# Layer 1's input normalization moved from VectorE to ScalarE, feature evictions split 15 to 9, in a new order of layer 0

## The chip, the cores and the metric

The kernel runs on one Trainium2 chip, on all 8 of its cores. Each core runs the same program on its own share of the tokens and nothing is exchanged between cores. The metric is the device time of the slowest core, in microseconds. The engines of a core are TensorE (PE in the profile), VectorE (DVE), ScalarE (ACT), GpSimd (POOL) and SyncE (SP, which here only issues transfers).

## The reference

One inference step of a two-layer backbone of width 1024. Each layer adds a gated mixer of the normalized, modulated input; layer 0 is a mixer of gated recurrences (6 heads or head pairs), layer 1 is a retention (8 heads).

```python
for l in range(DEPTH):                      # DEPTH = 2
    h_c = rms_norm(x_c, norm_w[l]) * (1.0 + sc_c) + sh_c      # the same for h_l, x_l
    if l % 2 == 0:
        out_c, st_a, st_b = even_mixer(h_c, ...)
    else:
        out_c, st_c = odd_mixer(h_c, ...)
    x_c = x_c + g_c * out_c                                   # the same for x_l
y = rms_norm(x, final_norm_w)

def rms_norm(x, w):
    y = xf * lax.rsqrt(jnp.mean(xf * xf, axis=-1, keepdims=True) + EPS)
    return (y * w.astype(jnp.float32)).astype(x.dtype)

def bidir_scan(q, k_pair, v, lg_pair, s0):
    # a chunkwise gated linear scan forward and one backward, outputs summed
    ...
```

A mixer is: projections of h; per head a log gate, its cumulative sum, decayed queries and keys, masked scores, chunk states, outputs; a group norm times a SiLU gate; then an output projection.

## The kernel before

A core holds 1536 tokens as 12 blocks of 128, in three groups q of 4 blocks (q = 2 is blocks 8 to 11). The features of all tokens, `hT`, stay in on-chip memory as bf16 with the feature on the partition.

Layer 0 is written as a table, `ORDER`, with one list of short words for each of four engines. A word is an operation and its indices: `K501` is K of head 5, group 0, direction 1; `J70` is half 0 of block 7. Each engine runs its list in its own order, and waits on semaphores for what a word needs. Nothing else sets the order in layer 0. The words are:

- `h`: features of layer 0: TensorE transposes the normalized input of a group, and ScalarE or VectorE scales, shifts and evicts it to `hT`. `H`: the same for layer 1 (`features1`, `modulate1`).
- `a b q k g y z l v`: projections (L624, L640) and their evictions on ScalarE. `m`, `n`: modulation and gate rows.
- `L` log of the gate on ScalarE, `X` scan on VectorE and two exponentials on ScalarE, `E` ends, `C` keys, `A` gain difference, `B` flagged gain on POOL, `M` decayed query and key on VectorE, `S` scores and their mask, `T` transposed keys, `K` chunk states (TensorE, then a chain of four on VectorE, then POOL), `O` outputs, `R` the group norm's root (ScalarE) and the scaling with it (POOL, L1891).
- `J`: the output projection of a half block (L760) and its product with the gate row on VectorE (L1563). `Y` on VectorE: the sum with the block's input in one of four slots `xin` (L1572). `Y` on ScalarE: the square sum and root of that sum (L1015 to L1019). `N`: the sum times its root, to bf16, on VectorE (L1436). A block's `H` needs `N` of all 4 blocks of its group.
- `W V Q w Z` on POOL: issues of weight loads. `Q` loads layer 0's output weight (L1797), `w` a layer 1 weight (L1896).

Blocks are output in the order 8, 9, 10, 11, 0, 1, ..., 7. Since there are four slots, block 4 takes the slot of block 0: SyncE stores block 0 after its `Y` and loads block 4 into the slot when the store and `N` of block 0 are done (`x1_out`, `x_in`). TensorE writes to 8 PSUM banks in turn: a word waits until the word 8 places ahead of it in its list has been evicted (`bank_free`). Layer 1 follows without a table: its first projection needs all `H` of group 0 and the bank of the last word of the list.

The same multiplication as `N`, on ScalarE, stands in the final norm (L1183).

## Time and profile before

| | us |
|---|---|
| median of 3 runs | 675.05 (672.52 to 675.53) |
| the profiled execution, its own time | 673.07 |
| its span on the slowest core (core 7) | 671.5 |
| spans of all cores | 667.5 to 671.5 |
| busy: TensorE, ScalarE, VectorE, POOL | 600.7, 479.6, 446.0, 244.6 |

The span is the time from the first to the last instruction of the slowest core; busy time is that in which an engine executes. Positions such as 358.01 are microseconds from the span's start. Layer 0's features begin at 46, the output products J at 313 and layer 1 at 378 us.

### The profile page before, as it was taken

The numbers are of one execution on the slowest core, as the hardware profiler recorded it, in microseconds if no ns is written. First come the engines' busy times: TensorE is split into PE (matmuls) and PEld (weight loads), VectorE is DVE, ScalarE is ACT, GpSimd is POOL, SyncE is SP. The second block draws the span as 40 slices with busy tenths as digits, with TensorE's granted clock in tenths as the row PEclk, the third lists the DMA queues.
The fourth block names the chain that finished last, engine by engine and source line by source line (L and its number), as shares of the span: only waits on it lengthen the run. The fifth ranks groups of instructions, "written<-read, shape, count | busy, mean of one in ns | idle before, by whom it ended". The sixth has DMA issues, their size and how long they took to land.

```text
span 671.5 us, 14185 instructions; the slowest of 8 cores (667.5 to 671.5 us)
## 1 busy us (share of the span) xinstructions
PE 600.7 (89%) x4528; PEld 357.8 (53%) x4528; DVE 446.0 (66%) x777; ACT 479.6 (71%) x842; POOL 244.6 (36%) x302
## 2 busy tenths in 40 slices
PE   0139999999999999999998899999999999997994
PEld 0136565666655675554544557564756646454442
DVE  0413667889998898884799624664756556476776
...
GB/s 237 203 167 235 54 50 119 2 118 115 159 60 66 93 56 7 116 111 244 235 249 190 152 70 80 56 70 47 122 60 107 48 57 127 63 89 208 153 169 176
DMA packets 41796, 79.56 MB, mean 118 GB/s; under 512 B 3534, under 2 KB 28778, under 8 KB 38908
## 3 DMA queue, kind: packets, MB, share of 16 engines
...
q8 instruction: 38, 0.62, 0.4%
q14 instruction: 34, 0.28, 0.2%
...
## 4 chain that ended last, share of the span: by engine, by line
PE 62%; ACT 11%; DMA 10%; DVE 8%; issue 6%; POOL 1%; DVEq 0%; ACTq 0%; another core or an unknown queue 0%; POOLq 0%; SPq 0%
PE P L624 18%; DMA mem<-w_v 7%; PE P L808 6%; PE P L760 3%; PE O L624 3%; PE S L624 3%; PE Y L760 2%; PE O L902 2%; PE X L624 2%; PE X L760 2%; DMA mem<-x 1%; PE S L880 1%; PE Y L868 1%; PE O L905 1%; PE O L640 1%
## 5 line engine op out<-in xcount | busy, mean ns | idle before, releaser
L624 PE MATMUL P<-hT,mem 128*128 128x512 bf16 x736 | 173.1, 383 | 3.7 <-ACT mem L1219 2.0
L624 PEld LDWEIGHTS P<-hT,mem 128*128 128x128 bf16 x736 | 70.8, 98 | 84.2 <-issue 10.7
L1921 POOL TENSOR_TENSOR mem<-mem 128x512 bf16<-128x512 f32 x24 | 27.7, 1156 | 139.8 <-ACT mem L1258 133.4
L1478 DVE TENSOR_TENSOR_SCAN mem<-consts_sb,mem 128x516 f32<-128x516 f32 x36 | 50.0, 1388 | 4.1 <-DVE mem L1476 0.5
L1818 POOL TENSOR_TENSOR xe<-mem,zero 128x8 f32<-128x8 f32 x36 | 11.2, 320 | 113.0 <-DVE mem L1478 111.0
L1640 DVE TENSOR_TENSOR mem<-P,mem 128x512 bf16<-128x512 f32 x32 | 21.9, 684 | 41.1 <-PE P L624 41.1
L808 PE MATMUL P<-mem,hT 128*128 128x256 bf16 x384 | 45.4, 273 | 0.2 <-DVE mem L1643 0.2
L1662 DVE TENSOR_TENSOR mem<-S,mem 128x512 bf16<-128x512 f32 x48 | 32.8, 685 | 14.0 <-PE S L880 14.0
L624 PE MATMUL S<-hT,mem 128*128 128x512 bf16 x176 | 40.8, 379 | 0.0
L808 PEld LDWEIGHTS P<-mem,hT 128*128 128x128 bf16 x384 | 37.5, 98 | 5.3 <-issue 0.5
L1891 POOL TENSOR_TENSOR ogT<-ogT,mem 128x512 bf16<-128x512 bf16 x24 | 29.6, 1235 | 27.8 <-ACT mem L1169 22.9
L1654 DVE TENSOR_TENSOR mem<-X,mem 128x512 bf16<-128x512 f32 x32 | 22.1, 692 | 23.6 <-PE X L831 23.4
L760 PE MATMUL P<-mem,ogT 128*128 128x512 bf16 x144 | 34.3, 386 | 0.0
L1912 POOL TENSOR_TENSOR mem<-mem 128x1024 bf16<-128x1024 bf16 x16 | 34.0, 2152 | 0.1
L1874 POOL TENSOR_TENSOR mem<-mem 128x512 bf16<-128x512 f32 x24 | 26.5, 1108 | 20.4 <-DVE mem L1533 20.4
L624 PE MATMUL O<-hT,mem 128*128 128x512 bf16 x144 | 33.7, 379 | 0.2 <-ACT mem L1084 0.2
L1234 ACT ACTIVATE mem<-Y,wtok 128x512 bf16<-128x512 f32 x32 | 20.3, 685 | 16.7 <-PE Y L848 16.7
L578 PE MATMUL O<-scondT,mem 128*128 128x6 bf16 x160 | 5.0, 173 | 29.7 <-DMA mem<-ada_w 29.7
L1248 ACT ACTIVATE mem<-O 128x512 bf16<-128x512 f32 x24 | 14.2, 591 | 23.5 <-PE S L916 16.0
L1695 DVE SCALAR_TENSOR_TENSOR ogT<-O,colsA,mem 128x512 bf16<-128x512 f32 x24 | 18.0, 749 | 19.1 <-POOL mem L1921 19.1
L1211 ACT CAST mem<-P 128x512 bf16<-128x512 f32 x24 | 14.1, 587 | 23.2 <-PE P L808 23.2
L1499 DVE SCALAR_TENSOR_TENSOR mem<-mem 128x512 bf16<-128x512 f32 x36 | 25.5, 709 | 6.7 <-ACT mem L1132 2.9
...
## 6 DMA issues: line engine op xcount, KB each, us to landing
...
```

The source lines that it names most:

```text
L624: mm = eng.matmul(bank[:, :], lhsT=W[:, kc, c0:c0 + 128], rhs=hT[:, kc, tok0:tok0 + 512], start=kc == 0, stop=kc == 7)
L760: mm = eng.matmul(bank[:, :], lhsT=ogT[:, ch, b * 128:(b + 1) * 128], rhs=Wo[hf][:, ch, :], start=ch == 0, stop=ch == 7)
L808: mm = eng.matmul(bank[:, j * 256:(j + 1) * 256], lhsT=hT[:, kc, (b0 + j) * 128:(b0 + j + 1) * 128], rhs=Wv1[g % 2][:, kc, :], start=kc == ...
L1478: eng.tensor_tensor_scan(out=lx[d][q], data0=starts, data1=lx[d][q], initial=0.0, op0=ALU.mult, op1=ALU.add if (d == 0) == (p < 4) else AL ...
L1499: eng.scalar_tensor_tensor(out=qt[d][q], in0=Ep[ix % 2], scalar=BIG, in1=qr[q], op0=ALU.min, op1=ALU.mult)
L1640: eng.tensor_tensor(out=xbf1[i % 2], in0=bank[:, :], in1=sinb[:, c:c + 512], op=ALU.mult).then_inc(*d_t2.up(key))
L1654: eng.tensor_tensor(out=dst, in0=RB[:, :], in1=t1_t, op=ALU.add).then_inc(*d_q.up(key))
L1662: eng.tensor_tensor(out=P1[n % 4].rearrange("p a t -> p (a t)"), in0=S[n % 2][:, :], in1=Dm[h % 2].rearrange("p a t -> p (a t)"), op=ALU.m ...
L1874: eng.tensor_tensor(out=Sn1[d][:, b0:b0 + 4, :], in0=U1[d][:, b0 + d:b0 + d + 4, :], in1=ge1[:, 8 * d + b0:8 * d + b0 + 4].unsqueeze(2).to ...
L1891: eng.tensor_tensor(out=og, in0=og, in1=rr[Ra.index(e) % 2], op=ALU.mult).then_inc(*g_r.up(e))
L1912: eng.tensor_tensor(out=qd[d].rearrange("p (s t) -> p s t", t=256), in0=q1[h % 2][:, 0:1024].rearrange("p (s t) -> p s t", t=256), in1=Er[ ...
L1921: eng.tensor_tensor(out=rs1, in0=r1[n % 2], in1=gates(h)[:, p * 512:(p + 1) * 512], op=ALU.mult).then_inc(*g_w.up((h, p)))
```

## The change

`N` runs on ScalarE as an activation with a scale, with a semaphore line of its own. Of the 24 evictions `H`, VectorE has 15 and ScalarE 9, where each had 12, and the split no longer goes by even and odd feature chunks. The order tables of all four engines are new. SyncE gets one wait, for POOL's last `E`, ahead of the load of layer 1's constants.

```diff
 ORDER = {
     "PE": """
-        h22 h26 h25 h20 h00 h27 h02 h21 h23 h04 h24 h07 h03 h05 h01 h06 a02 v05 b00 ...
+        h01 h02 h03 h05 h06 h00 h27 h22 h21 h07 h24 h04 h25 h23 h26 h20 b00 a00 v00 ...
...
+        a_x1 = line("act_normed1", [e[1] for e in seq("ACT", "N")])
...
-        d_n = line("dve_norm", [(0, b) for b in first_blocks] + [({"c": 0, "N": 1}[e[0]], e[1]) for e in plan["DVE"] if e[0] in "cN"])
+        d_n = line("dve_norm", [(0, b) for b in first_blocks] + [(0, e[1]) for e in seq("DVE", "c")])
...
             if e[0] in "hH":
-                return (a_h if e[2] % 2 == 0 else d_h).at(({"h": 0, "H": 1}[e[0]],) + e[1:])
+                k = ({"h": 0, "H": 1}[e[0]],) + e[1:]
+                return (a_h if k in a_h.pos else d_h).at(k)
...
                 for j in range(4):
-                    pe.wait_ge(*d_n.at((1, q * 4 + j)))
+                    pe.wait_ge(*a_x1.at(q * 4 + j))
...
+            def normed1(e):
+                b = e[1]
+                i = last_blocks.index(b)
+                act.wait_ge(*a_n.at((1, b, "r")))
+                if 1 <= i < 4:
+                    act.wait_ge(*p_k0.end())
+                    act.wait_ge(*p_s0.end())
+                    act.wait_ge(*p_t0.end())
+                elif i:
+                    act.wait_ge(*p_o0.end())
+                else:
+                    act.wait_ge(*d_m0.end())
+                eng.activation(out=xn1[i], in_=xin[i % 4], func=AF.Copy, scale=stat[:, 12 + b:13 + b]).then_inc(*a_x1.up(b))
...
-            def normed1(e):
-                b = e[1]
-                i = last_blocks.index(b)
-                dve.wait_ge(*(a_n.at((1, b, "r"))))
...
-                eng.tensor_scalar(out=xn1[i], in0=xin[i % 4], scalar1=stat[:, 12 + b:13 + b], scalar2=None, op0=ALU.mult).then_inc(*d_n.up((1, b)))
...
                     sp.wait_ge(*st_x1[i % 4].at(last_blocks[i - 4]))
-                    sp.wait_ge(*d_n.at((1, last_blocks[i - 4])))
+                    sp.wait_ge(*a_x1.at(last_blocks[i - 4]))
...
                     for b in last_blocks[0:4]:
                         x_in(b)
+                    sp.wait_ge(*g_x.end())
                     eng.dma_start(out=c1[:, :], in_=c1_d[:, :]).then_inc(*ld_c1.up("c"))
```

The tables are told here by the instructions that they make. First VectorE's queue at the end of layer 0, before the change, from the sum of block 4 to that of block 7 (L1563 evicts a J product, L1572 is a sum, L1436 is N, L1442 is an H):

```order
L1572 TENSOR_TENSOR mem<-mem 128x1024
L1563 TENSOR_TENSOR mem<-P0,mem 128x512
L1436 TENSOR_SCALAR mem<-mem,stat 128x1024
L1442 TENSOR_SCALAR hT<-S0,A_l,modT 128x512
L1442 TENSOR_SCALAR hT<-P1,A_l,modT 128x512
L1563 TENSOR_TENSOR mem<-X,mem 128x512
L1572 TENSOR_TENSOR mem<-mem 128x1024
L1436 TENSOR_SCALAR mem<-mem,stat 128x1024
L1563 TENSOR_TENSOR mem<-Y,mem 128x512
L1563 TENSOR_TENSOR mem<-P0,mem 128x512
L1572 TENSOR_TENSOR mem<-mem 128x1024
```

These begin with the sum of block 5; the sum of block 4 and two J evictions stand ahead of them. The same place after the change (L1567 evicts, L1576 is a sum, L1446 is an H):

```order
L1576 TENSOR_TENSOR mem<-mem 128x1024
L1446 TENSOR_SCALAR hT<-Y,A_l,modT 128x512
L1446 TENSOR_SCALAR hT<-O1,A_l,modT 128x512
L1567 TENSOR_TENSOR mem<-P0,mem 128x512
L1446 TENSOR_SCALAR hT<-P1,A_l,modT 128x512
L1567 TENSOR_TENSOR mem<-S0,mem 128x512
L1576 TENSOR_TENSOR mem<-mem 128x1024
L1567 TENSOR_TENSOR mem<-X,mem 128x512
L1446 TENSOR_SCALAR hT<-Y,A_l,modT 128x512
L1567 TENSOR_TENSOR mem<-P0,mem 128x512
L1576 TENSOR_TENSOR mem<-mem 128x1024
```

The two N are gone and four H stand there instead of two. After the last of these rows VectorE has ten more H, the last one on bank P0, where it had eight H and two N.

Second, ScalarE's last rows in layer 0 before the change, from the statistics of block 7 (L1015 to L1019) on; L1052 is an H:

```order
L1015 ACTIVATE mem,stat<-mem 128x1024
L1017 ACTIVATE stat<-stat,cst_t 128x1
L1019 ACTIVATE stat<-stat 128x1
L1052 ACTIVATE hT<-X,modT,A_l 128x512
L1052 ACTIVATE hT<-O1,modT,A_l 128x512
L1052 ACTIVATE hT<-Y,modT,A_l 128x512
L1052 ACTIVATE hT<-O0,modT,A_l 128x512
L1052 ACTIVATE hT<-S1,modT,A_l 128x512
L1052 ACTIVATE hT<-P0,modT,A_l 128x512
L1052 ACTIVATE hT<-X,modT,A_l 128x512
```

And after it, from the H and the N of block 6 on (L1185 is N, L1054 is an H):

```order
L1054 ACTIVATE hT<-O0,modT,A_l 128x512
L1185 ACTIVATE mem<-mem,stat 128x1024
L1017 ACTIVATE mem,stat<-mem 128x1024
L1019 ACTIVATE stat<-stat,cst_t 128x1
L1021 ACTIVATE stat<-stat 128x1
L1185 ACTIVATE mem<-mem,stat 128x1024
L1054 ACTIVATE hT<-P0,modT,A_l 128x512
L1054 ACTIVATE hT<-X,modT,A_l 128x512
L1054 ACTIVATE hT<-Y,modT,A_l 128x512
L1054 ACTIVATE hT<-S0,modT,A_l 128x512
L1054 ACTIVATE hT<-Y,modT,A_l 128x512
L1054 ACTIVATE hT<-S1,modT,A_l 128x512
```

N now follows its block's statistics in the same queue, and one H fewer follows.

Third, POOL's queue at the end of the heads, before the change. L1797 is the issue of the second output weight, L1844 to L1847 the gain difference of head 5, L1853 its flagged gain, L1891 an R, L1896 a layer 1 weight load, L1874 a K:

```order
L1844 TENSOR_TENSOR mem<-xe_0 128x8
L1845 TENSOR_TENSOR mem<-xe_1 128x8
L1846 TENSOR_TENSOR mem<-xe_0,zero 128x4
L1847 TENSOR_TENSOR mem<-xe_1,zero 128x4
L1797 DMA mem<-w_o 128x4096
L1891 TENSOR_TENSOR ogT<-ogT,mem 128x512
L1853 TENSOR_TENSOR mem<-mem,gmul 128x16
L1891 TENSOR_TENSOR ogT<-ogT,mem 128x512 x2
L1874 TENSOR_TENSOR mem<-mem 128x512
L1896 DMA mem<-w_h 128x3072
```

And after it (L1801 is the output weight, L1822 an E, L1848 to L1851 the gain difference, L1857 the gain, L1895 an R, L1900 the loads):

```order
L1801 DMA mem<-w_o 128x4096
L1895 TENSOR_TENSOR ogT<-ogT,mem 128x512
L1822 TENSOR_TENSOR xe_1<-mem,zero 128x8
L1848 TENSOR_TENSOR mem<-xe_0 128x8
L1849 TENSOR_TENSOR mem<-xe_1 128x8
L1850 TENSOR_TENSOR mem<-xe_0,zero 128x4
L1851 TENSOR_TENSOR mem<-xe_1,zero 128x4
L1895 TENSOR_TENSOR ogT<-ogT,mem 128x512 x3
L1857 TENSOR_TENSOR mem<-mem,gmul 128x16
L1900 DMA mem<-w_h 128x3072 x2
L1895 TENSOR_TENSOR ogT<-ogT,mem 128x512 x2
```

The gain difference has moved behind the output weight's issue, and both layer 1 loads ahead of the last two R rows shown.

## Rows read from the trace of the kernel before

**Rows 1.** Busy time by stretch: us; PE, PEld, DVE, ACT, POOL busy (count), granted clock, DMA

```profile
46.00:113.00 67.00, 65.15 (x503) 40.68 (x501) 39.84 (x63) 61.32 (x91) 15.34 (x28) 1.00 0.60 119
113.00:297.00 184.00, 180.42 (x1665) 113.80 (x1664) 159.91 (x282) 166.67 (x277) 103.68 (x163) 1.00 0.40 81
297.00:313.00 16.00, 15.00 (x128) 7.80 (x127) 10.53 (x22) 11.48 (x21) 10.42 (x17) 0.82 0.87 237
313.00:346.00 33.00, 33.00 (x183) 15.73 (x183) 23.38 (x33) 17.47 (x36) 9.79 (x9) 0.93 0.86 224
346.00:366.00 20.00, 19.46 (x114) 9.68 (x113) 18.77 (x25) 10.27 (x23) 1.90 (x2) 1.00 0.84 244
366.00:378.00 12.00, 7.04 (x66) 6.33 (x65) 11.71 (x17) 9.44 (x17) 0.77 (x2) 0.62 0.27 92
378.00:671.50 293.50, 275.90 (x1768) 159.50 (x1766) 173.65 (x308) 187.84 (x348) 91.64 (x62) 0.98 0.44 102
```

**Rows 2.** Timeline of POOL and TensorE, end of the heads: start us, us, what [idle before]

```profile
305.63 1.16 POOL L1891 TENSOR_TENSOR ogT<-ogT,mem 128x512 bf16<-128x512 bf16 x1 [1.35 <-ACT mem L1169]
307.73 0.59 POOL L1896 DMA_DIRECT2D mem<-w_h  x1
...
307.83 0.64 PE L705 MATMUL P<-mem 128*64 128x128 bf16 x8 [1.00 <-ACT mem L1149]
312.88 3.59 PE L760 MATMUL Y<-mem,ogT 128*128 128x512 bf16 x8
318.89 1.89 PE L760 MATMUL O<-mem,ogT 128*128 128x512 bf16 x8
```

**Rows 3.** The chain of waits, in order of time: start us, us, what

```profile
342.22 5.73 DMA y<-mem
348.07 9.84 DMA mem<-x
```

**Rows 4.** Timeline of VectorE, blocks 0 and 4 to 7

```profile
339.40 0.74 DVE L1436 TENSOR_SCALAR mem<-mem,stat 128x1024 bf16<-128x1024 f32 x1
340.06 0.69 DVE L1563 TENSOR_TENSOR mem<-P,mem 128x512 f32<-128x512 f32 x1
340.92 1.23 DVE L1572 TENSOR_TENSOR mem<-mem 128x1024 f32<-128x1024 f32 x1 [0.17 <-DVE mem L1563]
...
358.01 1.23 DVE L1572 TENSOR_TENSOR mem<-mem 128x1024 f32<-128x1024 f32 x1 [0.33 <-DMA mem<-x]
...
363.39 0.81 DVE L1442 TENSOR_SCALAR hT<-S,A_l,modT 128x512 bf16<-128x512 f32 x1
364.11 0.81 DVE L1442 TENSOR_SCALAR hT<-P,A_l,modT 128x512 bf16<-128x512 f32 x1
...
368.95 1.23 DVE L1572 TENSOR_TENSOR mem<-mem 128x1024 f32<-128x1024 f32 x1 [0.17 <-DVE mem L1563]
...
372.21 0.75 DVE L1436 TENSOR_SCALAR mem<-mem,stat 128x1024 bf16<-128x1024 f32 x1
```

**Rows 5.** Timeline of ScalarE in the crossing

```profile
370.27 1.06 ACT L1015 ACTIVATE mem<-mem 128x1024 bf16<-128x1024 f32 x1
...
376.78 0.78 ACT L1052 ACTIVATE hT<-P,modT,A_l 128x512 bf16<-128x512 f32 x1 [0.50 <-PE P L596]
```

**Rows 6.** Timeline of TensorE, J products and the crossing

```profile
336.97 3.62 PE L760 MATMUL P<-mem,ogT 128*128 128x512 bf16 x16
...
364.22 1.89 PE L760 MATMUL P<-mem,ogT 128*128 128x512 bf16 x8
...
373.11 0.59 PE L596 MATMUL P<-identb,mem 128*128 128x128 bf16 x4 [0.73 <-DVE mem L1436]
...
377.81 5.91 PE L624 MATMUL P<-hT,mem 128*128 128x512 bf16 x16 [1.13 <-ACT hT L1052]
```

**Rows 7.** Groups from 313 to 378, N on VectorE: count, busy us, mean ns

```profile
L1436 DVE TENSOR_SCALAR mem<-mem,stat 128x1024 bf16<-128x1024 f32 x12 | 10.6, 881 | 1.4 <-ACT stat L1019 1.4
```

**Rows 8.** Groups of ScalarE from 600 us on, the final norm's multiplication

```profile
L1183 ACT ACTIVATE hT<-hT,stat 128x1024 f32<-128x1024 f32 x6 | 6.9, 1152 | 0.6
```

More of the change, by code:

```diff
@@ new lines @@
+        q02 S0000 q01 v01 S0010 a01 v10 v03 T000 b11 l40 S0110 m10 T011 T001 a10 v02 K000 a11 q10 g010 T021 g000 T010 K011 K001 a12 S0210 m11 b12 K010 T020
+        q12 l41 O000 S0200 S0100 g110 R000 q11 K020 O010 b21 K021 T100 a20 q21 a21 S1000 T110 S1110 R010 S1100 v11 T111 O020 g210 b20 a22 K100 S1200 K110 g120
+        g200 T121 K111 q20 T101 b22 v14 v15 K121 T120 K101 v12 S1210 v13 S1010 O110 K120 R020 a31 q22 O100 a30 m12 S2110 T210 O120 v20 T200 S2100 g220 b31
+        S2000 S2010 R100 T211 T201 K200 b30 R110 g320 K210 q30 a32 K211 b32 T221 S2210 K201 v25 K221 m13 S2200 v21 R120 T220 q32 O200 K220 q31 T300 O210 g300
@@ new lines @@
+        g310 k40 S3010 S3110 S3000 y40 z41 z40 v24 T311 O220 K300 v22 R200 K311 q41 T301 g420 g400 g410 K301 T310 T320 k41 K320 z42 k42 v23 T321 K310 q40
+        S3200 S3210 S3100 y42 K321 R210 y41 O300 z51 q42 R220 O310 O320 T400 g421 v30 T411 v35 S4111 v31 S4001 k50 y50 S4000 S4110 S4010 y52 S4011 K400 v34
+        R300 T420 K411 v33 y51 R310 k52 T421 T401 q52 K420 k51 K401 S4101 S4200 T410 q50 S4211 z50 K421 S4201 z52 K410 S4100 S4210 R320 O400 g411 g401 O421
+        O420 O410 O411 g500 q51 T521 O401 m04 T520 S5201 R420 v32 g501 K521 K520 R411 S5210 g521 S5211 g520 g510 g511 S5010 S5200 S5111 T511 R410 m05 S5110
@@ new lines @@
+        K420 X520 S4101 K401 S4200 S4211 K421 S4201 K410 S4210 S4100 X521 X501 M521 O400 M520 O420 O410 O421 X511 O411 S5201 m04 O401 X510 K521 M511 X500 M501
+        S5210 S5211 K520 S5010 S5200 M500 S5111 S5110 m05 O521 M510 O520 S5000 S5001 K511 S5011 K501 K500 J81 S5100 J80 K510 Y8 O501 J90 S5101 J91 Y9 O510
+        O500 Ja0 Ja1 Ya Jb0 Jb1 Yb J01 J00 O511 Y0 J10 J11 Y1 J20 J21 Y2 H21 J30 J31 Y3 J41 J40 Y4 J50 J51 Y5 H07 H01 J61 H24 J60 Y6 J71 H04 J70 Y7 H02 H25
+        H27 H05 H22 H14 H17 H12 H11 H15
@@ L146 @@
+        B20 C221 E300 R020 R100 C300 K200 K210 C311 W4 K211 A22 K201 C310 E301 C301 E311 E310 E320 K221 K220 E321 R120 A30 B30 A32 R110 C320 C321 E411 K311
+        Z04 R200 E401 K300 K320 W5 K301 K310 K321 E410 R220 E421 E400 E420 A40 A42 R210 B40 K400 R300 E520 K411 K401 K421 K420 K410 E511 R320 Z05 E521 A52
+        R310 Q0 E500 R420 E510 K520 K521 Q1 R411 E501 A50 R410 R421 R521 B50 w1 w0 R520 R400 K511 K501 K500 K510 R401 R501 R500 R511 R510
     """,
```

67 lines of the change are left out of this document (23 added, 44 removed).

## Prediction, made before the changed kernel ran

> **What bounds the kernel now.** I read the table by stage first [rows 1]. From 46 us, when layer 0's first features are made, to 366 us, when its last output product ends, TensorE is busy for all but about 7.0 us of 320 (1.85, 3.58, 1.00, 0 and 0.54 in the five stretches). So layer 0 is TensorE-bound almost everywhere, although ScalarE (61.3 of 67, then 166.7 of 184) and VectorE (159.9 of 184) are close behind. The order changes no product, so in layer 0 it can only return those 7 us, what the lower clock costs, or what it adds. The one stretch of another kind is the crossing into layer 1, 366 to 378 us: TensorE is busy 7.0 of 12 us, VectorE 11.7. Layer 1 behind it has no table of orders and is 293.5 us of the span that the change cannot touch except at its start.
>
> The clock is the second thing. It falls from 2.4 to 1.2 GHz twice: the granted clock is 0.82 in 297 to 313 and 0.93 in the next 33 us, together 16 x 0.18 + 33 x 0.07 = 5.2 us of lost clock, and 0.62 in the crossing [rows 1]. The first fall is visible on the products: TensorE waits 1.00 us before row 307.83, the J product at 312.88 takes 3.59 us, the one at 318.89 takes 1.89 [rows 2].
>
> Third, the chain of waits through the crossing. It does not run through TensorE but through a buffer: Y of block 0 at 340.9, its store of 5.73 us, the load of block 4 into the same slot, 9.84 us, then Y of block 4 at 358.01 [rows 3, 4]. From there VectorE's queue sets the pace: Y of block 7 at 368.95, ScalarE's statistics from 370.27, N of block 7 at 372.21 [rows 4, 5], the first feature product that needs it at 373.11, and layer 1's first projection at 377.81, which waited for the last eviction on its bank, ScalarE's at 376.78 [rows 5, 6].
>
> **The change, part by part.**
>
> *Twelve normalizations N go from VectorE to ScalarE.* On VectorE one takes 0.88 us in the mean [rows 7]; undisturbed it holds the queue 0.66 us (339.40 to 340.06) [rows 4]. On ScalarE the same operation at the same width exists in the final norm: 1.15 us [rows 8]. So 12 x 1.15 = 13.8 us are added to ScalarE, three evictions H (0.78 us, the row at 376.78 [rows 5]) leave it, -2.3, net +11.5. ScalarE is busy 17.5 + 10.3 + 9.4 = 37.2 of the 65 us from 313 to 378 [rows 1]; with 48.7 of 65 it still has room, and the free time hides the price, except in the last link. VectorE loses 12 x 0.88 = 10.6 and gains 3 x 0.72 = 2.2 us (363.39 to 364.11 is one H) [rows 4].
>
> The Trainium skill speaks against this part: "ScalarE: Activation LUTs", section "Rules for kernel authors", says that a multiplication belongs on VectorE and not on ScalarE. The rows agree on the price of one (0.88 against 1.15 us), and by that rule the twelve would cost 3.3 us more in sum than they save. I do not follow it for the time, because in this stretch VectorE is the engine waited for and ScalarE is not.
>
> *VectorE's queue between Y of block 4 and Y of block 7.* Before, that distance is 368.95 - 358.01 = 10.94 us, and holds six J evictions, two N and two H. After, by the order, it holds six J, no N and four H: 10.94 - 2 x 0.66 + 2 x 0.72 = 11.06. Nothing is gained in this window; the moved evictions fill the room.
>
> *When Y of block 4 starts.* It waits for the load, and the load for the store of block 0. From Y of block 0 to Y of block 4 are 17.09 us [rows 3, 4], all transfer. So what counts is how much sooner Y of block 0 comes. Its second product ends at about 336.97 + 3.62 / 2 = 338.8 [rows 6]; VectorE took it only at 340.06 because of the N ahead, and Y followed 0.86 us later. Now the N is gone, but one gated eviction (O of head 5) stands between product and Y. I put Y at 338.9 + 0.86 + about 0.6 for that eviction = 340.35, 0.55 us sooner. Then Y of block 4 is at 357.45 and Y of block 7 at 368.5, ending near 369.7, against 370.2.
>
> *The last link.* ScalarE's statistics take 372.21 - 370.27 = 1.94 us to the start of N. The N then takes 1.15 instead of 0.75 us: +0.40 on the path. With Y and N of block 6 and an H ahead of it, ScalarE is free at about 369.9, and the first product behind N starts at 369.9 + 1.94 + 1.15 + 0.15 = 373.1, as now. From there to layer 1's first projection took 4.70 us (373.11 to 377.81). Now 5 of the last 8 H are VectorE's and the very last bank is freed by VectorE; at 0.72 us each they are about as long as the slow products, so I take 4.5 us: 377.6. Gain 0.2 us. Bounds: if the load comes as now and ScalarE lags, a loss of 0.6; if the transfers shrink because the loads of blocks 1 to 3 are issued some 2 us sooner (they waited for N), the sum of block 7 follows its own product (J ends near 366.1, the sum was at 368.95 instead of about 367), which gives 2 us [rows 4, 6]. The loads and the store of block 0 do overlap now, so I take 0.9, inside the bounds.
>
> *The rest of the order.* The number of changes between ScalarE's two function sets is 38 in both orders, so table loads cost the same. The start gains nothing: the first unit can begin a little sooner, but the third input block's features wait for a transfer as before. A new wait of the SyncE queue (all ends E of layer 0 before the load of the layer 1 constants) has behind it the first states, the rope tables, two state stores and the block stores; the last E stands far ahead of the J products and I cost it at 0, hidden behind the wait for VectorE's last M that is already there. Stalls in the 251 us of heads cannot be read from an order; before they are 5.4 us. I take the same, with 0 and 9 as bounds.
>
> *Where the order looks tighter.* In POOL's queue the last E, the gain difference of head 5 and so the scaled gain now stand behind the issue of the second output weight, which waits for the last head's last unit; and both w_h loads now stand ahead of the last R of blocks 8 to 11, instead of behind it: in the trace that R is at 305.63 and the first such load at 307.73 [rows 2]. Two issues of 0.59 us plus the later start make that R about 1.5 us too late for the first J product. Before, TensorE stalls 1.0 us at the same place [rows 2]. Net: a loss of 0.5 us.
>
> **Sum.** Gain at the crossing 0.9, loss at the first J product 0.5, start 0, middle 0: a gain of 0.4 us. The profiled execution had 673.07 us with a span of 671.5; it becomes 672.7. The median of the runs shown is 675.05, which is 2.0 above it, so the forecast is 674.6 us. A measurement of this kernel can tell about 0.5% (3.4 us) from no change.
>
> **The rivals.**
>
> *A: the clock holds.* If the tail of layer 0's heads is denser, TensorE does not go below 2.4 GHz at 307 us and gets back up to the 5.2 us computed above, or the middle's 5.4 us of stalls shrink to 1 or 2. For it: the fall began right at a 1.00 us wait [rows 2]. Against it: the same kinds of short products precede it in both orders. Time: 674.6 - 5.2 = 669.4. [...] Chance 0.28.
>
> *B: slower, by POOL's late gain.* The gain of head 5 comes late, VectorE's four chains of K start late, and the O product of blocks 0 to 3 that follows the third J waits as well as the first J. Price: a stall of 1.5 us grows to 3 us, and each such wait lets the clock stay at 1.2 GHz for one J longer (3.59 - 1.89 = 1.7 us each, two of them): 1.5 us more stall and 3.4 us of clock, 4.9 us over the forecast, 679.5. It decides once the gain is over 2 us later than now against the first J product. Chance 0.20, with the middle's stalls growing to 9 us included.
>
> *C: ScalarE becomes what the crossing waits for.* The 13.8 us fall where its queue is late, and each Y waits behind an N. Time: the loss of 0.6 above instead of the gain of 0.9, so 676.1, within no change. Chance 0.07.
>
> **Numbers.** Forecast case 0.45, C 0.07, A 0.28, B 0.20. Faster by over 0.5% (under 671.7) comes from A: 0.28. Slower by over 0.5% (over 678.4) from most of B: 0.18; the rest is no change: 0.54. The range takes in A and most of B: 669.0 to 679.0. The likeliest case's own range, from 2 us gained at the crossing to 0.6 lost there, with the 0.5 us at J, is 673.0 to 676.2.
>
> **What would show it.** Right: Y of block 4 waits for its load and starts 0.3 to 1 us sooner; N on ScalarE takes 1.1 to 1.2 us; VectorE idles a little from 346 to 366; the first layer 1 projection starts 0 to 2 us sooner relative to the last J; layer 1's length is unchanged. Wrong: total TensorE idle before the last J far from 7 us, a granted clock in the first J products of 1.0, or a wait of several us for POOL's gain or R there.

## The result, and the profile after

| | before | after |
|---|---|---|
| median | 674.69 us (672.52 to 675.53, 4 runs) | 680.18 us (679.57 to 680.80, 4 runs) |
| ratio | | 1.0089, 95% interval 1.0067 to 1.0112: 0.9% slower |
| the profiled execution, its own time | 673.07 us | 680.53 us |
| span of the slowest core | 671.5 us (core 7) | 679.0 us (core 5) |

The forecast was 674.6 us with a range to 679.0: the time lies outside it. In a few executions, of whatever kernel, the cores of one die show a lower granted clock and the time is 4 to 14% longer; ratios and their intervals leave those out. To see where the loss went, I cut each core's span at four places that can be read in any of the traces: layer 0's first projection, the first J product, the end of the last J, and layer 1's first projection. Medians over the eight cores, in us (stalls are TensorE's waits of over 0.15 us between the first projection and the first J product, the wait of that J itself left out):

| | start | heads | stalls in them | J | crossing | layer 1 to the end |
|---|---|---|---|---|---|---|
| before | 54.1 | 259.7 | 5.5 | 53.1 | 10.3 | 291.7 |
| after | 54.6 | 264.2 | 9.3 | 53.5 | 11.9 | 293.1 |

The slowest cores of the two executions give the same picture: start +1.7, heads 259.8 to 264.1 (+4.3), J +0.2, crossing 11.7 to 11.9 (+0.2), layer 1 +0.9, together the 7.5 us between the spans. (The medians of all executions differ by less, 5.5 us.) So the largest part lies in the heads, far from N and its evictions. The table by stage of after (columns as in [rows 1]; the stretches are moved to the same places of the program):

```profile
46.00:113.00 67.00, 64.44 (x543) 41.40 (x544) 40.27 (x62) 59.93 (x91) 13.07 (x29) 1.00 0.64 121
113.00:302.00 189.00, 181.04 (x1594) 112.69 (x1593) 163.81 (x279) 164.88 (x272) 97.38 (x157) 0.99 0.40 78
302.00:319.00 17.00, 16.78 (x143) 8.80 (x142) 11.11 (x17) 15.08 (x27) 12.80 (x20) 0.81 0.73 198
319.00:352.00 33.00, 33.00 (x206) 16.00 (x206) 24.14 (x37) 21.00 (x39) 12.14 (x10) 0.94 0.91 248
352.00:372.40 20.40, 20.40 (x119) 10.12 (x118) 14.75 (x19) 15.34 (x29) 1.76 (x2) 1.00 0.81 234
372.40:384.40 12.00, 5.03 (x66) 4.25 (x64) 11.48 (x16) 11.20 (x20) 0.91 (x2) 0.85 0.28 92
```

In the second stretch TensorE is idle for 8.0 of 189 us where it was idle for 3.6 of 184 [rows 1], and the granted clock there is 0.99 instead of 1.00. VectorE's busy time grew by 3.9 us in it although it has no more instructions (279 against 282); that is the lead. The fall of the clock at the first J (0.81, 0.94) is as before.

TensorE's longest waits in the heads of after, from its timeline on core 5 (start, us, what, idle before and who ended it):

```profile
124.13 0.38 PE L745 MATMUL O<-mem,onesb 128*128 128x512 bf16 x1 [3.06 <-ACT mem L1160]
156.07 1.14 PE L642 MATMUL O<-mem,hT 128*128 128x256 bf16 x9 [1.55 <-DVE mem L1537]
174.47 0.28 PE L689 MATMUL O<-mem 128*128 128x64 bf16 x4 [0.81 <-DVE ogT L1554]
```

Behind the first stands ScalarE, which waited 3.15 us for VectorE's scan X; and the scan took 3.90 us. These are ScalarE's row, VectorE's, and GpSimd's in the same time (L1878 and L1887 are K and its ends, L1829 a C, L1822 an E):

```profile
118.23 3.90 DVE L1482 TENSOR_TENSOR_SCAN mem<-consts_sb,mem 128x516 f32<-128x516 f32 x1
122.21 0.63 ACT L1133 ACTIVATE mem<-mem 128x512 f32<-128x512 f32 x1 [3.15 <-DVE mem L1482]
118.25 1.05 POOL L1878 TENSOR_TENSOR mem<-mem 128x512 bf16<-128x512 f32 x1
119.25 1.05 POOL L1887 TENSOR_TENSOR mem<-mem 128x512 f32<-128x512 f32 x1
120.28 0.76 POOL L1829 TENSOR_SCALAR mem<-mem,lbt 128x512 f32<-128x512 f32 x1
122.27 0.20 POOL L1822 TENSOR_TENSOR xe<-mem,zero 128x8 f32<-128x8 f32 x1 [1.24 <-DVE mem L1482]
```

A scan with nothing beside it takes 1.23 us. GpSimd's C ends at 121.04, the scan at 122.13: it looks as if the scan stood still through three GpSimd instructions and did its 1.23 us when they were over. The one that precedes TensorE's second wait is alike: 3.56 us from 150.76, while GpSimd issues a weight load, scales an R and writes a K, up to 153.23:

```profile
150.76 3.56 DVE L1482 TENSOR_TENSOR_SCAN mem<-consts_sb,mem 128x516 f32<-128x516 f32 x1
150.43 0.60 POOL L1793 DMA_DIRECT2D mem<-w_h  x1
151.06 1.17 POOL L1895 TENSOR_TENSOR ogT<-ogT,mem 128x512 bf16<-128x512 bf16 x1
152.19 1.04 POOL L1878 TENSOR_TENSOR mem<-mem 128x512 bf16<-128x512 f32 x1
```

This is no accident of one core: the three longest scans of after take 3.89 to 3.90, 3.56 to 3.58 and 2.84 to 2.85 us on all eight cores, and the two longest of before 2.47 to 2.48 and 2.60 to 2.61 us. Adding up what scans, M, N and sums took over their undisturbed time on core 5 in layer 0, I find about 12.2 us in 18 instructions before and 17.9 us in 18 after, each beside a GpSimd instruction. The groups of VectorE from 60 to 300 us show it (count, busy us, mean ns); before (core 7), then after (core 5), the scan and the second instruction of M:

```profile
L1478 DVE TENSOR_TENSOR_SCAN mem<-consts_sb,mem 128x516 f32<-128x516 f32 x36 | 50.0, 1388 | 4.1 <-DVE mem L1476 0.5
L1500 DVE SCALAR_TENSOR_TENSOR mem<-mem 128x512 bf16<-128x512 f32 x36 | 28.4, 789 | 0.0
```

```profile
L1482 DVE TENSOR_TENSOR_SCAN mem<-consts_sb,mem 128x516 f32<-128x516 f32 x36 | 53.0, 1472 | 3.7
L1504 DVE SCALAR_TENSOR_TENSOR mem<-mem 128x512 bf16<-128x512 f32 x34 | 29.9, 880 | 0.0
```

The wait costs twice on some cores. After the 3.06 us of idleness TensorE's projection at 124.34 takes 3.21 us where such a one takes 1.89; the granted clock from 118 to 134 us is 0.89 on core 5, as on cores 0, 1 and 6 (1.8 us lost on each), 0.79 on core 4, and 1.00 on cores 2, 3 and 7, with the same wait of 3.05 to 3.06 us on all eight.

At the first J product, where the prediction expected a wait for R, seven cores wait for 0.34 us at most. Core 3 waits 1.44 us, for an R that stands behind the two issues of layer 1 weights (L1900), as forecast:

```profile
314.29 1.13 POOL L1900 DMA_DIRECT2D mem<-w_h  x2
315.42 2.31 POOL L1895 TENSOR_TENSOR ogT<-ogT,mem 128x512 bf16<-128x512 bf16 x2
316.76 5.30 PE L762 MATMUL S<-mem,ogT 128*128 128x512 bf16 x16 [1.44 <-POOL ogT L1895]
```

Core 3 is the only one whose clock had not fallen yet: the fall comes at 317.0 us there and at 310.0 to 314.4 on the others, which therefore reach the product later. All runs below with the heads of after show the same pair. Of their 72 cores, after's own eight included, 23 lost at most 0.5 us of clock in the last 10 us ahead of the first J, and these wait there for 1.44 to 1.82 us (17 for R, 6 for VectorE's chain of K); the other 49 lost 2.2 us or more and wait for 0.34 us at most. With the heads of before the clock falls on every core and the first J waits on none. So the late R is real, and it seems that most cores do not meet it because the lower clock has made them late themselves.

The crossing of after, core 5. VectorE's sums Y of block 0, 4 and 7 (rows answering to [rows 4]):

```profile
347.62 1.22 DVE L1576 TENSOR_TENSOR mem<-mem 128x1024 f32<-128x1024 f32 x1
364.34 1.23 DVE L1576 TENSOR_TENSOR mem<-mem 128x1024 f32<-128x1024 f32 x1 [2.15 <-DMA mem<-x]
375.39 1.23 DVE L1576 TENSOR_TENSOR mem<-mem 128x1024 f32<-128x1024 f32 x1 [0.17 <-DVE mem L1567]
```

ScalarE's statistics and N of block 7, VectorE's last eviction, and TensorE's first product behind N and layer 1's first projection (answering to [rows 5, 6]):

```profile
376.71 1.06 ACT L1017 ACTIVATE mem<-mem 128x1024 bf16<-128x1024 f32 x1
378.63 1.15 ACT L1185 ACTIVATE mem<-mem,stat 128x1024 bf16<-128x1024 f32 x1
383.31 0.80 DVE L1446 TENSOR_SCALAR hT<-P,A_l,modT 128x512 bf16<-128x512 f32 x1
379.93 0.38 PE L598 MATMUL P<-identb,mem 128*128 128x128 bf16 x4 [2.36 <-ACT mem L1185]
384.36 5.19 PE L626 MATMUL P<-hT,mem 128*128 128x512 bf16 x16 [1.41 <-DVE hT L1446]
```

The prediction read this place on the slowest core of before, where 4.70 us pass from the first product behind N to the first projection [rows 6]. On core 5 of the same execution it is 3.26 us (the whole crossing is 11.7 us on that slowest core, and 10.2 to 10.5 on the seven others):

```profile
373.93 0.38 PE L596 MATMUL P<-identb,mem 128*128 128x128 bf16 x4 [0.74 <-DVE mem L1436]
377.19 3.61 PE L624 MATMUL P<-hT,mem 128*128 128x512 bf16 x16 [1.29 <-ACT hT L1052]
```

### The profile page after: what moved, and what is told of

It is laid out like the page before. It is cut to its first block, busy times and chain, and to the rows that moved or that the text cites. A ratio compares the mean times of both kernels' runs of the same rounds, so it can differ in the third digit from the quotient of the medians.

```text
span 679.0 us, 14133 instructions; the slowest of 8 cores (674.5 to 679.0 us)
## 1 busy us (share of the span) xinstructions
PE 601.7 (89%) x4528; PEld 356.7 (53%) x4528; DVE 447.6 (66%) x768; ACT 489.5 (72%) x851; POOL 240.6 (35%) x302
## 3 DMA queue, kind: packets, MB, share of 16 engines
q1 hardware_dynamic: 34316, 38.50, 17.9%
## 4 chain that ended last, share of the span: by engine, by line
PE 67%; DVE 11%; issue 7%; DMA 6%; ACT 6%; DVEq 0%; POOL 0%; ACTq 0%; another core or an unknown queue 0%; POOLq 0%
PE P L626 19%; DMA mem<-ada_w 6%; PE P L810 6%; PE P L762 4%; PE O L626 3%; PE X L762 2%; PE Y L762 2%; PE O L642 2%; DVE mem L1537 2%; PE O L904 2%; PE S L762 2%; PE S L626 2%; DVE mem L1504 2%; PE Y L626 2%; DVE mem L1503 2%
## 5 line engine op out<-in xcount | busy, mean ns | idle before, releaser
L1482 DVE TENSOR_TENSOR_SCAN mem<-consts_sb,mem 128x516 f32<-128x516 f32 x36 | 53.0, 1472 | 3.7
L1895 POOL TENSOR_TENSOR ogT<-ogT,mem 128x512 bf16<-128x512 bf16 x24 | 29.6, 1234 | 22.0 <-ACT mem L1171 22.0
L762 PE MATMUL P<-mem,ogT 128*128 128x512 bf16 x152 | 35.7, 382 | 0.0
L626 PE MATMUL O<-hT,mem 128*128 128x512 bf16 x152 | 35.4, 379 | 0.0
L1878 POOL TENSOR_TENSOR mem<-mem 128x512 bf16<-128x512 f32 x24 | 26.8, 1119 | 18.2 <-DVE mem L1537 18.1
L1503 DVE SCALAR_TENSOR_TENSOR mem<-mem 128x512 bf16<-128x512 f32 x36 | 28.0, 778 | 7.1 <-ACT mem L1091 3.0
L1504 DVE SCALAR_TENSOR_TENSOR mem<-mem 128x512 bf16<-128x512 f32 x36 | 31.3, 869 | 0.0
L1822 POOL TENSOR_TENSOR xe<-mem,zero 128x8 f32<-128x8 f32 x36 | 11.8, 339 | 53.9 <-DVE mem L1482 53.6
## 6 DMA issues: line engine op xcount, KB each, us to landing
mem<-ada_w POOLq DMA_DIRECT2D x12, 1024.0 KB, 10.5
mem<-w_h POOLq DMA_DIRECT2D x6, 1024.0 KB, 10.2
```

Source lines behind the costliest of these rows:

```text
L626: mm = eng.matmul(bank[:, :], lhsT=W[:, kc, c0:c0 + 128], rhs=hT[:, kc, tok0:tok0 + 512], start=kc == 0, stop=kc == 7)
L762: mm = eng.matmul(bank[:, :], lhsT=ogT[:, ch, b * 128:(b + 1) * 128], rhs=Wo[hf][:, ch, :], start=ch == 0, stop=ch == 7)
L1482: eng.tensor_tensor_scan(out=lx[d][q], data0=starts, data1=lx[d][q], initial=0.0, op0=ALU.mult, op1=ALU.add if (d == 0) == (p < 4) else AL ...
L1503: eng.scalar_tensor_tensor(out=qt[d][q], in0=Ep[ix % 2], scalar=BIG, in1=qr[q], op0=ALU.min, op1=ALU.mult)
L1504: eng.scalar_tensor_tensor(out=kt[i % 3], in0=Em[ix % 2], scalar=BIG, in1=kr[d if p < 4 else 0][q], op0=ALU.min, op1=ALU.mult).then_inc(*d ...
L1878: eng.tensor_tensor(out=Sn1[d][:, b0:b0 + 4, :], in0=U1[d][:, b0 + d:b0 + d + 4, :], in1=ge1[:, 8 * d + b0:8 * d + b0 + 4].unsqueeze(2).to ...
```

## The experiments

Theory A: the loss is made in the heads by the new order, in which VectorE's scans and products M meet GpSimd's instructions; the crossing adds a little. Theory B: it is made by N on ScalarE and the crossing. Theory C, later: the heads' stalls come from the order, whatever GpSimd does. All ratios are to the kernel before, run on the same chip in the same session. The medians by stage (as above; stalls are those in the heads):

| | ratio (95%) | heads | stalls | J | crossing | layer 1 |
|---|---|---|---|---|---|---|
| e1 | 1.0028 (1.0013 to 1.0043) | 260.4 | 6.2 | 53.0 | 12.8 | 292.5 |
| e2 | 1.0011 (0.9995 to 1.0026) | 260.4 | 6.5 | 53.2 | 10.8 | 291.7 |
| e3 | 1.0088 (1.0068 to 1.0107) | 264.6 | 9.0 | 53.8 | 10.2 | 293.3 |
| e4 | 1.0005 (0.9990 to 1.0020) | 257.2 | 4.4 | 53.3 | 11.9 | 293.1 |
| e5 | 0.9937 (0.9914 to 0.9959) | 255.8 | 1.8 | 52.2 | 10.3 | 291.5 |
| e6 | 1.0054 (1.0026 to 1.0083) | 260.0 | 7.3 | 54.2 | 12.0 | 292.2 |
| e7 | 1.0044 (1.0031 to 1.0056) | 259.8 | 7.1 | 54.4 | 11.9 | 292.9 |
| e8 | 1.0023 (1.0004 to 1.0043) | 261.4 | 7.0 | 52.8 | 10.5 | 292.2 |
| e9 | 1.0029 (1.0017 to 1.0042) | 260.0 | 6.7 | 54.1 | 11.9 | 291.2 |
| e10 | 1.0040 (1.0023 to 1.0057) | 260.0 | 6.7 | 54.9 | 10.7 | 293.3 |
| e11 | 1.0037 (1.0023 to 1.0051) | 259.4 | 6.7 | 54.1 | 12.3 | 292.3 |
| e12 | 1.0017 (1.0003 to 1.0032) | 260.5 | 6.1 | 52.9 | 11.4 | 291.3 |
| e13 | 1.0039 (1.0026 to 1.0052) | 259.6 | 7.0 | 54.1 | 12.1 | 291.6 |
| e14 | 0.9983 (0.9964 to 1.0002) | 259.4 | 4.8 | 52.3 | 10.3 | 291.8 |

### Which part of the change loses the time

**e1: N alone moved.**

```diff
 ACT, order of before
-... H00 H24 Y5 Y6 H26 H22 Y7 H04 H06 H02 ...
+... H00 N4 H24 Y5 N5 Y6 H26 N6 H22 Y7 N7 H04 H06 H02 ...
 DVE, order of before
-... H07 H01 J61 Y6 N5 J70 J71 Y7 N6 H03 H27 N7 H21 ...
+... H07 H01 J61 Y6 J70 J71 Y7 H03 H27 H21 ...
```

> The order of before in every list, H split 12 to 12 as before; only the twelve N are taken out of VectorE's list and stand in ScalarE's, each right behind its block's statistics. Theory A (the loss of 5.5 us is made in the heads by the new order, where VectorE's instructions are held up by GpSimd's, and the crossing adds a little): the heads stay at 259.7 us from first projection to first J with TensorE stalls of about 5.5 us, the crossing (last J to layer 1's first projection) goes from 10.3 to 11 to 12 us because ScalarE now has 12 H and the N, and the time is 675 to 677 us. Theory B (the loss comes with N on ScalarE and its crossing): most of the 5.5 us is already here, 678 to 681 us.

677.2 against 675.48 us. The heads are within 0.7 us of before's; the crossing is 2.6 us longer. With twelve H left on it ScalarE is what the crossing waits for: its statistics of block 7 start at 373.10 on core 5 though the sum ended at 370.86, since those of block 6, an H, an N and another H stand ahead, and VectorE idles 1.91 us for the products behind N.

```profile
373.10 1.05 ACT L1018 ACTIVATE mem<-mem 128x1024 bf16<-128x1024 f32 x1
375.01 1.15 ACT L1186 ACTIVATE mem<-mem,stat 128x1024 bf16<-128x1024 f32 x1
377.00 0.81 DVE L1447 TENSOR_SCALAR hT<-P,A_l,modT 128x512 bf16<-128x512 f32 x1 [1.91 <-PE P L599]
```

**e2 and e3: the two orders spliced at J01.**

```diff
 e2: each list up to J01 (PE), n00 (ACT), J00 (DVE), R501 (POOL)
-from after
+from before, with N8 and N9 in ACT's
 and from there on as in after
 e3: each list up to the same places as in after, with N8, N9 and Na in DVE's,
-and from there on as in after
+and from there on as in before
```

> All words up to J01 in the order of before, from there on the order of after with N on ScalarE and H 15 to 9. Theory A: the heads are those of before (259.7 us, stalls 5.5), J and crossing those of after (53.5 and 11.9 us): 675.5 to 677.5 us. Theory B: 679 to 681 us.

> All words up to J01 in the order of after, from there on the order of before, N on VectorE and H 12 to 12 (and the wait for GpSimd's last E on SyncE, without which the load of layer 1's constants would not be safe). Theory A: the heads take 264.2 us with stalls of about 9 us, the crossing 10.3 us as before: 678.5 to 680 us. Theory B: 674 to 676 us.

676.07 and 681.1 against 675.48 us. e3, which has no N on ScalarE and the old split, has the whole loss (1.0088, after itself 1.0089); e2, which has the whole change of work and the old heads, has 1.0011, not told from no change. Theory B has fallen. e1 against e2 also shows what the split of 15 to 9, with its order, is good for: with N on ScalarE it takes 2 us off the crossing.

### What the heads' order does

**e4, e5: GpSimd's K made small, in after and in before.** The values of 120 of 128 columns of each head's chunk states are left out from head 1 on, and head 0's states are multiplied by zero.

```diff
+                w = 8 if p else 128
-                eng.tensor_tensor(out=Sn1[d][:, b0:b0 + 4, :], in0=U1[d][:, b0 + d:b0 + d + 4, :],
+                eng.tensor_tensor(out=Sn1[d][:, b0:b0 + 4, 0:w], in0=U1[d][:, b0 + d:b0 + d + 4, 0:w],
```

> The order of after; GpSimd's chunk states K and their ends write 8 of 128 value columns in heads 1 to 5 (the rest of the states stays zero, which head 0 sets), so 60 of its 1.1 us instructions shrink to about 0.25 us while every word, wait and order stays. C and R keep their size. Theory A (VectorE's scans and decays are held while GpSimd's tensor instructions run, and the new order lets them meet): the stretched time of VectorE in layer 0 falls from 18 to some 8 to 10 us, TensorE's stalls in the heads from 9.3 to 6 to 7.5 us, the heads from 264.2 to 261 to 262.5. Theory C (the stalls come from the order itself, whatever GpSimd does): heads stay at 263.5 to 264.2.

> The same reduction in the kernel before, as the control. Theory A: the heads gain less than after does, 0 to 1 us (259 to 259.7), so that the gap of 4.5 us between the two orders shrinks to 1.5 to 3 us. Theory C: both gain alike and the gap stays at 4.5 us.

674.37 and 668.52 against 673.74 us. After's heads lose 7.0 us, before's 3.9, so the gap of 4.5 us between the orders shrinks to 1.4. The stretched time of VectorE on core 5 falls from 17.9 to 8.0 and from 12.2 to 3.8 us. I had expected less from both: also the kernel before spends some 4 us in this way. The mean of the scans, e4 and e5:

```profile
L1482 DVE TENSOR_TENSOR_SCAN mem<-consts_sb,mem 128x516 f32<-128x516 f32 x36 | 48.8, 1356 | 3.7
```

```profile
L1478 DVE TENSOR_TENSOR_SCAN mem<-consts_sb,mem 128x516 f32<-128x516 f32 x36 | 46.9, 1302 | 4.1 <-DVE mem L1476 0.5
```

Theory C cannot make the gap shrink. Nor is it the clock: e5 lost 3.5 us of clock in the heads where before lost 3.1. But the edit also makes GpSimd's own results earlier, so these two do not by themselves say which order it is that loses; e7 does. Head 0 keeps its size in both, and with it the scan of 3.90 us and TensorE's longest wait, near 124: both still stand in e4, the wait with 3.05 to 3.06 us on all cores.

**e6: GpSimd's keys C made small, in after.** The keys of 504 of 512 columns stay unscaled.

```diff
-eng.tensor_scalar(out=kr[d][q], in0=kr[d][q], ...
+eng.tensor_scalar(out=kr[d][q][:, 0:8], in0=kr[d][q][:, 0:8], ...
```

> The order of after; GpSimd's keys C work on 8 of 512 columns (the keys of the other columns stay unscaled), 24 instructions of 0.8 us shrink to about 0.25. Theory A: the scan that took 3.90 us at 118 takes about 3.4, the heads gain 0.3 to 1 us. Theory C: 264.2 us as before.

678.93 against 673.74 us. The scan that took 3.90 takes 3.16 us, shorter by about the 0.76 of the C behind which it stood. The heads are 4.2 us shorter, more than the 0.3 to 1 expected; 2.0 of it are stalls, and the clock of 0.89 on core 5 from 118 to 134 us is 1.00 here. TensorE's wait behind that scan is 1.23 us instead of 3.06. The time alone would not tell this run from after (interval 1.0026 to 1.0083); the trace does.

**e7: two pairs of neighbours exchanged on VectorE.** Nothing is left out and no other list is touched.

```diff
 DVE
-... K001 S0210 m11 K010 X110 S0100 M100 ...
+... K001 S0210 m11 X110 K010 S0100 M100 ...
-... O020 K100 S1200 X210 K110 X201 K111 ...
+... O020 K100 S1200 K110 X210 X201 K111 ...
```

> The order of after with two pairs of neighbours exchanged on VectorE and nothing else: the scan X110 ahead of the chain K010 (so that it starts before GpSimd's run of K, ends and C, which held it for 2.67 us), and the chain K110 ahead of the scan X210 (so that TensorE's bank is free before the scan is held). No work is left out. Theory A (the new order's loss is scans that meet GpSimd's instructions): the scan X110 takes 1.23 to 1.5 us, TensorE's stalls of 3.06 us at 124 and 1.55 us at 156 go or fall below 1 us, and the heads fall from 264.2 to 260.5 to 262.5 us; the time from 0.9 percent above before to 0.3 to 0.6 percent. Theory C (the stalls are spread over the order and these two are chance): the heads stay at 263.5 to 264.5 us.

678.72 against 675.62 us: 1.0044 where after has 1.0089, and the heads at 259.75 instead of 264.18 us, all of what the new order had lost in the heads and 0.75 better than I had expected at best. This is the experiment that decides where the heads' loss comes from. In the time it takes back half of the loss (0.45 of 0.89%); the start (55.3 against 54.1 us), J, crossing and layer 1 stay 1.1 to 1.7 us each above before's medians in this execution. The scan X110 and what follows it, VectorE and GpSimd, core 5:

```profile
116.81 1.23 DVE L1482 TENSOR_TENSOR_SCAN mem<-consts_sb,mem 128x516 f32<-128x516 f32 x1
117.96 1.68 DVE L1537 SCALAR_TENSOR_TENSOR mem<-mem,O 128x128 f32<-128x128 f32 x4
...
121.30 1.52 DVE L1504 SCALAR_TENSOR_TENSOR mem<-mem 128x512 bf16<-128x512 f32 x1
```

```profile
116.83 2.04 POOL L1887 TENSOR_TENSOR mem<-mem 128x512 f32<-128x512 f32 x1
118.82 0.60 POOL L1798 DMA_DIRECT2D mem<-w_v  x1
119.79 1.03 POOL L1878 TENSOR_TENSOR mem<-mem 128x512 bf16<-128x512 f32 x1 [0.37 <-DVE mem L1537]
120.80 1.48 POOL L1887 TENSOR_TENSOR mem<-mem 128x512 f32<-128x512 f32 x1
```

Now the scan starts 0.02 us ahead of GpSimd's instruction and takes 1.23 us, and it is GpSimd's that is held, 2.04 instead of 1.04 us, where nobody waits for it. The scan ends 4.09 us sooner, at 118.04; 1.42 of it is the exchange itself, as the chain K010 no longer stands ahead, and 2.67 is the hold that is gone. ScalarE's exponentials are there 3 us sooner, TensorE's wait of 3.06 us is gone, and from 118 to 134 us the engine is busy for 15.54 instead of 12.94 us at a clock of 1.00. The wait at 156 did not vanish: it is 1.84 us for ScalarE, at 154.18. Stalls fell by 2.2 us; the other half of the 4.4 is not in the waits but in TensorE's own time, of which 1.8 us is clock on a core such as core 5.

**e8, e14: the same applied to before.** Three pairs, then the two of them that were good.

```diff
 DVE, order of before
-... S2110 S2000 X300 S2100 ...       (e8 only)
+... S2110 X300 S2000 S2100 ...       (e8 only)
-... S2010 K201 X311 S2210 ...
+... S2010 X311 K201 S2210 ...
-... S3010 K311 M310 X411 ...
+... S3010 M310 K311 X411 ...
```

> A candidate: the kernel before with three pairs exchanged on VectorE, so that the scan X300 stands ahead of S2000, the scan X311 ahead of K201, and the product M310 ahead of K311; these three were stretched by 1.2, 0.6 and 0.8 us, and TensorE waited 0.77, 0.62 and 1.21 us behind them. Theory A: heads 258.5 to 259.5 us instead of 259.7, the time 0 to 1.5 us under before. If the meetings only move to the next instruction: 259.5 to 260.5, no change.

> A candidate: e8 without its swap of S2000 and X300, which made TensorE wait 2.23 us for the bank of S2000. Left are the scan X311 ahead of K201 and M310 ahead of K311, behind whose places TensorE waited 0.62 and 1.21 us in the kernel before and 0 and 0.97 in e8. Heads 259 to 260 us, the time 0 to 1 us under before.

e8: 677.35 against 675.62 us. X300 was not ready at its new place, was still held for 1.25 us, and S2000 behind it freed its bank late, so that TensorE waited 2.23 us:

```profile
173.54 0.42 DVE L1476 TENSOR_REDUCE mem<-mem 128x4 f32<-128x256 f32 x1 [0.66 <-ACT mem L1116]
174.07 2.47 DVE L1478 TENSOR_TENSOR_SCAN mem<-consts_sb,mem 128x516 f32<-128x516 f32 x1
...
177.37 0.58 PE L670 MATMUL P<-identb,mem 128*128 128x128 bf16 x4 [2.23 <-DVE mem L1541]
```

e14 without it: 673.1 against 674.0 us, ratio 0.9983 with an interval that holds 1. It is faster than after beyond doubt (1.0089), and the fastest of the complete kernels here, but it is not told from before.

### The crossing

**e9, e11, e13: the crossing of after, with e7's swaps.** e9 and e13 change which eviction frees the last bank; e11 takes the N of block 7 back to VectorE.

```diff
 e9  PE  -... H14 H17 H12 H10 H16 H11 H13 H15
         +... H14 H15 H17 H12 H16 H11 H13 H10
     ACT -... N7 H20 H06 H03 H10 H13 H16
         +... N7 H20 H06 H03 H16 H13 H10
     DVE -... H27 H05 H22 H14 H17 H12 H11 H15
         +... H27 H05 H22 H14 H15 H17 H12 H11
 e13 PE  +... H14 H17 H12 H10 H11 H15 H13 H16
     ACT +... N7 H20 H06 H03 H10 H16 H13
 e11 ACT -... Y7 N7 H20 ...
         +... Y7 H20 ...
     DVE -... Y7 H02 H25 H27 H05 ...
         +... Y7 H02 H25 H27 N7 H05 ...
```

> The two swaps of e7 and, at the end of layer 0, the last eight H turned so that TensorE's last word is H10, which ScalarE evicts third from H16 on, instead of H15, VectorE's last. Theory: of the crossing's 1.65 us, 0.4 to 0.5 are the longer N on ScalarE and the other 1.2 are VectorE, which ends its last H at 11.7 us behind the last J and frees the bank that layer 1's first projection waits for. Then the crossing falls from 11.9 to 11.0 to 11.4 us. Rival: the crossing is set by the low clock and the N alone, 11.7 to 12.2 us. The time: 0 to 0.8 us under e7.

> e7 (the order of after with its two swaps) with one N of twelve, that of block 7, back on VectorE, behind three H that stand ahead of it; the other eleven stay on ScalarE. Theory: the last N is on the crossing's path twice, as 1.15 instead of 0.75 us before TensorE's last eight feature products, and as 1.1 us in which ScalarE evicts nothing, since its six last H stand behind it. Then the crossing falls from 11.9 to 10.6 to 11.2 us on cores whose load of block 4 comes equally late (Y of block 7 about 3 us behind the last J's end). Rival: VectorE, with ten H and the N behind its last Y, ends later by the same amount, 11.7 to 12.2 us.

> e7 again with the last eight H turned: TensorE's last word is H16, which ScalarE evicts fifth of its last six (H10, H16, H13), where e9 had it last of ScalarE's and after has it last of VectorE's. Nothing else changes, N stays on ScalarE, H 15 to 9. Theory: layer 1's first projection waits for the eviction of the last word alone, and both engines end their evictions at about 11.4 to 11.7 us behind the last J; so what counts is the place of that one in the queue, and the crossing falls by one eviction, to 10.9 to 11.2 us (before, where it stood last but one on ScalarE: 10.3). Rival: the projection waits for the clock and for N, 11.7 to 12.0 us.

Against before beside them: 677.98 to 675.61, 678.06 to 675.95, 676.6 to 674.0 us. None shortened the crossing in the median (11.9, 12.3, 12.1). It can be cut in three: from the last J's end to Y of block 7, from there to TensorE's first product behind the last N, and from there to layer 1's first projection (the last link). Medians over the eight cores, us:

| | to Y of block 7 | to the product behind N | last link |
|---|---|---|---|
| before | 2.84 | 4.16 | 3.27 |
| after | 2.96 | 4.54 | 4.43 |
| e1 | 0.97 | 6.67 | 5.18 |
| e2 | 1.57 | 4.53 | 4.45 |
| e9 | 2.97 | 4.54 | 4.38 |
| e11 | 2.97 | 4.23 | 5.14 |
| e12 | 2.05 | 4.22 | 5.14 |
| e13 | 2.96 | 4.53 | 4.70 |

Of the 1.65 us that after lost here, 0.1 are in the first part, 0.4 in the second, which is the longer N on ScalarE, and 1.2 in the last link. The two ends of the last link on core 5, e11 and e13:

```profile
378.44 0.38 PE L599 MATMUL P<-identb,mem 128*128 128x128 bf16 x4 [2.05 <-DVE mem L1448]
383.57 5.25 PE L627 MATMUL P<-hT,mem 128*128 128x512 bf16 x16 [2.00 <-DVE hT L1454]
```

```profile
373.90 0.38 PE L598 MATMUL P<-identb,mem 128*128 128x128 bf16 x4 [0.94 <-ACT mem L1185]
377.64 3.61 PE L626 MATMUL P<-hT,mem 128*128 128x512 bf16 x16 [1.13 <-ACT hT L1054]
```

From the one row to the other are 5.13 and 3.74 us, on core 5 of after 4.43. In e11 the rival is right: the product behind N came 0.3 us sooner, but VectorE has ten H behind its last sum and now the N between them, and the last link grew by 0.7 us. In e9 both engines' last evictions end together, 11.4 and 11.7 us behind the last J on core 5. In e13 the order of three words gave 0.7 us against after on core 5, as expected; but on five of the eight cores the link is 4.69 to 4.91 us, longer than after's 4.43, and the median shows no gain. So the length of the last link follows the queue of evictions that the awaited one stands in. How its 1.2 us divide between the ten H of VectorE and the clock is not settled.

**e10, e12: candidates.** e10 is e3 with the swaps of e7 and two more; e12 is e2 with the N of block 7 on VectorE.

```diff
 e10 ACT -... L201 X210 T101 g120 ...
         +... L201 T101 X210 g120 ...
     DVE -... M211 M200 O110 O100 ...
         +... M211 O110 M200 O100 ...
 e12 as e11, in e2
```

> A candidate that leaves nothing out: heads in the order of after with the two swaps of e7, two more (T101 ahead of X210 on ScalarE, O110 ahead of M200 on VectorE, for TensorE's stalls of 1.84 us at 154 and 0.81 us at 170), and from J01 on the order of before with N on VectorE. If the parts add: heads 258 to 259.5 us, crossing 10.3 us, and the time 1.5 us under to 0.5 us over before, which 5 rounds hardly tell from no change.

> A candidate: heads in the order of before, from J01 on the order of after with H 15 to 9, eleven N on ScalarE and that of block 7 on VectorE. If the theory of the crossing holds: heads 260 us, crossing 9.5 to 10.5 us instead of 10.8 with all N on ScalarE, the time within 0.1 percent of before, 674.5 to 676 us.

679.21 against 675.61, and 676.6 against 675.95 us. In e10 the two new swaps moved the stalls (1.38 at 154, a new 0.67 at 178) and gave nothing, and J grew to 54.9 us. e12 confirms e11: the crossing grew, from 10.8 to 11.4 us, and the last link from 4.45 to 5.14.

## Why the prediction was wrong

*What bounds the kernel now* held: TensorE, with ScalarE and VectorE close behind, and the crossing apart.

*The rest of the order* is the step that failed first of all. It took the middle's stalls as 5.4 us again, "with 0 and 9 as bounds", and so the middle as 0 in the sum. The stalls became 9.3 us, just over the bound, and drew lost clock after them: the median core lost 4.9 us of clock in the heads, where it had lost 3.1 before. The two overlap in part; together they make the heads' 4.5 us, more than half of what the stages lost. What caused it stood in the trace of before: scans of 2.48 and 2.60 us among 36 whose undisturbed time is 1.23. I read the queues of each engine for waits and not for instructions of unequal length, so GpSimd's list, which says when VectorE is held, was priced at its semaphores only.

*Twelve normalizations N*: 1.14 us each instead of 1.15, the price was right, and VectorE does idle from 352 us on (busy 14.8 of 20.4). "VectorE is the engine waited for and ScalarE is not" holds only with the split that goes with it: in e1, with N moved and H 12 to 12, it was ScalarE, and the crossing grew by 2.6 us. That is rival C, in a kernel of its own. The rule of the Trainium skill, "ScalarE: Activation LUTs", section "Rules for kernel authors", that a multiplication belongs on VectorE, agrees with e1 (1.0028). At the last block e11 and e12 bear out the price of the one multiplication (the product behind N comes 0.3 us sooner) and speak against the placement, since with the N back on VectorE the crossing was 0.4 and 0.6 us longer.

*VectorE's queue between Y of block 4 and Y of block 7*: forecast 11.06, measured 375.39 - 364.34 = 11.05 us.

*When Y of block 4 starts*: the wait for the load is there and longer, 2.15 us, and Y of block 0 to Y of block 4 is 16.72 instead of 17.09 us. But Y of block 0 is 28.67 us behind the first J, where it was 28.04; it did not come 0.55 us sooner (medians over the cores 28.3 and 27.8).

*The last link* is the second that failed: 0.2 us of gain were worked out, between a loss of 0.6 and a gain of 2, and 0.9 taken; the crossing lost 1.65 us. The working itself was close: N adds 0.38 us ahead of the product behind it (forecast 0.40), and 379.93 to 384.36 is 4.43 us, forecast 4.5. What was wrong is the 4.70 us it was compared with, one core's value at the low clock; the median core had 3.27. Against the core that was read, the crossing lost 0.2 us.

*Where the order looks tighter*: "that R about 1.5 us too late for the first J product" was right as far as R goes, 1.44 us on core 3. The net loss of 0.5 us was not: on seven cores the first J waited for 0.34 us at most. The first sixteen matmuls took 5.47 us where [rows 2] has 3.59 for eight, both in the fallen clock, and J as a whole is 0.3 us longer.

*Rival B* was priced by waits of 3 us at J, which did not come; only its clause on the middle's stalls did. That its 679.5 us lie close to the measured time is luck.

*Rival A* took the 1.00 us wait at 307 us for what begins the fall of the clock. The other cores of before speak against it: on cores 1 and 5 TensorE has no wait of over 0.15 us in the 20 us ahead of the fall and is busy for 10.0 of the last 10 us, and the clock falls all the same, at 307.4 and 305.3 us. In after that wait is gone on all cores, and the clock falls ahead of the first J on seven of the eight (0.81 from 302 to 319 us on core 5). On the eighth, core 3, the heads are 2.4 us shorter than the median and J is 1.7 us longer.

*Layer 1*, which the prediction took as unchanged, is 1.4 us longer in after, 1.6 in e3, the same in e2 and 0.5 shorter in e9. Most of this is the granted clock: its length times the share of the clock that was not granted is 5.5 us before (median core), 6.9 in after, 6.5 in e3, 6.3 in e2 and 4.7 in e9. Within the one execution of before, the cores go from 289.6 us with 3.3 us lost to 293.7 with 6.9. Why one core loses more of it than another is open.
